# How far GpSimd runs ahead of TensorE when it splits weights

## What was changed

The number of places stays. A new wait stands before the split of a slot: slot s waits until `w_used` is at least s - 1, which is until slot s-2 has been used. For the first two slots of a stage, `direct` unsplit slots just before it are allowed for. It is left out (`ahead`) for the first four slots of four stages: the two query projections, the feed-forward and the delta-rule output projection.

```diff
-RAW, PIECES = 4, 4
+RAW, PIECES, PACE = 4, 4, 2
...
-            def split(t, offset):
+            def split(t, direct, offset, ahead=False):
 
                 for j in range(RAW):
                     pool.wait_ge(w_in[j], t * 16 + 16)
+                    if not ahead:
+                        ge(pool, w_used, t * RAW + (j + 1 - PACE - (direct if j < PACE else 0)))
...
-            def turns(slot, n, offset):
+            def turns(slot, n, direct, offset, ahead=False):
                 t0 = slot // RAW
-                split(t0, offset)
+                split(t0, direct, offset, ahead)
                 if n > RAW:
                     with pool.Fori(t0 + 1, t0 + n // RAW) as t:
-                        split(t, offset)
-            turns(S_LRU[0], 2 * RAW, 8)
-            turns(S_LRU[2], 2 * RAW, 12)
-            turns(S_LOUT, 8, 16)
-            turns(S_Q[0], 16, 20)
-            turns(S_FFN, HALVES * 36, 24)
-            turns(S_GDN, 4 * GH + 8, 28)
-            turns(S_Q[1], S_MOE - S_Q[1], 32)
+                        split(t, 0, offset)
+            turns(S_LRU[0], 2 * RAW, 8, 8)
+            turns(S_LRU[2], 2 * RAW, 4, 12)
+            turns(S_LOUT, 8, 4, 16)
+            turns(S_Q[0], 16, 4, 20, ahead=True)
+            turns(S_FFN, HALVES * 36, 4, 24, ahead=True)
+            turns(S_GDN, 4 * GH, 4, 28)
+            turns(S_GDN + 4 * GH, 8, 0, 28, ahead=True)
+            turns(S_Q[1], S_MOE - S_Q[1], 4, 32, ahead=True)
```

More of the change, by code:

```diff
@@ L489, in _ @@
             with pool.If(over > 0):
-                turns(S_MOE, NE * 36, 32)
+                turns(S_MOE, NE * 36, 0, 32)
             with pool.Else():
```

## The program it belongs to

```python
for i in range(DEPTH):                      # DEPTH = 2
    mix = rglru_mixer(x) if i % 2 == 0 else gdn_mixer(x)   # recurrent block / gated delta rule, 8 heads
    x = layer_norm(alpha * x + mix)
    xa = mem_attention(x, mem_k[i], mem_v[i], wq[i], wo[i])
    x = layer_norm(alpha * x + xa)
    ff = swiglu(x, w_gu, w_down) if i % 2 == 0 else moe_ffn(x, router, w_gu, w_down)  # dense / top 2 of 8
    x = layer_norm(alpha * x + ff)
```

## Baseline

| | |
|---|---|
| time, median of three (range) | 2577.11 us (2575.06 to 2580.68) |
| the profiled execution, own time | 2579.44 us |
| its span in the trace | 2577.6 us |
| TensorE matmul busy | 2329.8 us, 90% |
| VectorE busy | 953.3 us, 37% |
| GpSimd busy | 997.5 us, 39% |
| wait of GpSimd for raw weights | 821.2 us |

### Profiler output for the unedited kernel

How to read it: one execution, slowest core, us unless ns; L and a number is a source line. 1 busy time by engine, 2 the same in 40 slices (tenths; PEclk the granted TensorE clock), 3 DMA queues, 4 the chain that set the end, 5 groups by cost and what they waited for, 6 DMA issues and landing times.

```text
span 2577.6 us, 42579 instructions
## 1 busy us (share of the span) xinstructions
PE 2329.8 (90%) x17174; PEld 2210.0 (86%) x17174; DVE 953.3 (37%) x1485; ACT 541.8 (21%) x1022; POOL 997.5 (39%) x1397
## 2 busy tenths in 40 slices
PE   8979979999999988999999779978599999999993
PEld 8978857899999977888888769948499999999993
DVE  3684433521011258666666655333201000000004
ACT  2342321300001134323332211321200000110103
POOL 4627643798888956333323104813100000000001
PEclk9989999999999999989988889989599999999996
DMA  7324442322222222111221103541456677788884
GB/s 279 98 66 142 163 163 76 98 89 90 82 90 90 88 77 85 46 51 54 59 61 53 39 23 123 189 172 34 152 180 208 191 242 242 232 262 281 282 288 164
DMA packets 98649, 348.09 MB, mean 135 GB/s; under 512 B 13504, under 2 KB 18752, under 8 KB 93616
## 3 DMA queue, kind: packets, MB, share of 16 engines
q1 hardware_dynamic: 73136, 279.08, 33.7%
q10 hardware_dynamic: 19328, 45.18, 5.2%
q0 software_dynamic: 6016, 21.43, 2.3%
HBM read 319.19 MB, written 26.47 MB: 134 GB/s over the span
## 4 chain that ended last, share of the span: by engine, by line
PE 58%; issue 20%; POOL 7%; DVE 6%; DMA 4%; ACT 2%; ACTq 1%; POOLq 0%; DVEq 0%; SPq 0%
PE ps L548 23%; PE ps L1134 14%; PE ps L1149 8%; PE ps L788 6%; POOL wl L470 5%; DMA raw<-weights 3%; POOL wh L466 2%; PE ps L649 1%; PE ps L687 1%; DVE x L1760 1%; PE ps L653 1%; DVE work L1804 1%; DVE work L1896 1%; DVE x L1748 1%; PE ps L1082 1%
## 5 line engine op out<-in xcount | busy, mean ns | idle before, releaser
L466 POOL TENSOR_TENSOR wh<-raw,tab 128x256 fp32r<-128x256 f32 x672 | 430.3, 672 | 821.3 <-DMA raw<-weights 821.2
L470 POOL TENSOR_TENSOR wl<-raw,wh 128x256 fp32r<-128x256 f32 x672 | 540.8, 837 | 0.0
L1134 PE MATMUL ps<-work,raw 128*128 128x128 f32 (+6 forms) x3072 | 423.0, 298 | 12.9 <-DMA raw<-weights 10.7
L1134 PEld LDWEIGHTS ps<-work,raw 128*128 128x128 f32 x3072 | 418.0, 190 | 16.6 <-DVE work L2252 8.3
L548 PE MATMUL ps<-xh,wh 128*128 128x272 f32 x2048 | 300.9, 297 | 46.5 <-ACT xh L1240 12.1
L548 PEld LDWEIGHTS ps<-xh,wh 128*128 128x128 f32 x2048 | 273.3, 193 | 59.1 <-ACT xh L1240 15.8
L548 PE MATMUL ps<-xh,wl 128*128 128x272 f32 x2048 | 306.3, 301 | 0.0
L548 PEld LDWEIGHTS ps<-xh,wl 128*128 128x128 f32 x2048 | 283.5, 199 | 2.4 <-issue 1.6
L548 PE MATMUL ps<-xl,wh 128*128 128x272 f32 x2048 | 284.0, 291 | 0.1
L548 PEld LDWEIGHTS ps<-xl,wh 128*128 128x128 f32 x2048 | 269.4, 191 | 0.4 <-DVE xl L1738 0.4
L517 POOL DMA_DIRECT2D rows_y<-moe_h x8 | 4.3, 538 | 654.3 <-DVE moe_h L2245 654.3
(11 more groups left out here) (378 smaller groups left out, 3039.4 us busy)
## 6 DMA issues: line engine op xcount, KB each, us to landing
raw<-weights SPq DMA_DIRECT2D x488, 512.0 KB, 3.8
moe_h<-cache SPq DMA_DIRECT2D x6, 2048.0 KB, 10.1
moe_h<-cache ACTq DMA_DIRECT2D x4, 2048.0 KB, 17.3
work<-cache SPq DMA_DIRECT2D x4, 2048.0 KB, 8.3
moe_h<-rows_x POOLq DMA_DIRECT2D x14, 512.0 KB, 8.0
rows_x<-lnsq ACTq DMA_DIRECT2D x9, 512.0 KB, 6.8
work<-scratch ACTq DMA_DIRECT2D x16, 272.0 KB, 4.0
work<-cache ACTq DMA_DIRECT2D x2, 2048.0 KB, 9.8
```

The source lines that it names most:

```text
L466: nc.gpsimd.tensor_tensor(flat(h1[:, k0:k1]), flat(r1[:, k0:k1]), one_col, MUL).then_inc(pool_hi, 1)
L470: low = nc.gpsimd.tensor_tensor(flat(l1[:, k0:k1]), flat(r1[:, k0:k1]), flat(h1[:, k0:k1]).bitcast(F), SUB)
L1134: last = mm(ps[:, j // 2, (j % 2) * c:(j % 2 + 1) * c], raw[:, slot % RAW, k, :], M_x[:, r % 2, k, 0:c], start=(k == 0), stop=(k == KT - 1))
```

## Forecast, written ahead of the run

TensorE, busy nine tenths of the span, was taken as the bound: 9 us of stalls against 2 us gained gave 2577 + 7 - 1 for absorbed stalls, 2583 us, range 2571 to 2595.

## Measured

New time over old: 0.9836, so faster.

The changed kernel takes 2536.64 us (median of four runs, 2536.01 to 2536.79) against 2578.89 us for the kernel before beside it (2575.06 to 2582.39). The ratio is 0.9836, 95% interval 0.9819 to 0.9853: 42 us faster.

The account below looks back on a forecast made before the run.

Parts of the forecast that it names:

- Work is neither removed nor added: only lead is lost.: All paced slots: splits, once up to four slots ahead, wait for slot s-2's use; work unchanged; no separate size.
- The shifted collisions in the heads: Delta-rule heads: GpSimd's splits meet VectorE at other moments; counted as nothing either way.
- The way to the other side: TensorE's stalls hide behind the residual's chain, delta-rule heads gain from later splits: 2569 us; chance of faster 0.17.
- 2 us behind the third LayerNorm: Third and fourth delta-rule slots' splits move behind the first slot's use and leave VectorE alone: 2 us gained.
- TensorE's stalls behind just-in-time splits, 9 us: Recurrent output 1.8, attention outputs 3.6, delta-rule output 3.0, recurrent input about 1: late splits stall TensorE, together 9 us.

## Looking back

### Why the prediction was wrong

The prediction was 2583 us, 0.2% slower; measured were 2536.64 us against 2578.89, 1.6% faster. The main cause: in the delta-rule heads GpSimd's splits used to start when weights had landed, some 4 us after TensorE's use of a slot, and so ran into VectorE's steps of the recurrence. TensorE then waited twice for about 2 us in each head, and behind the second wait its granted clock fell to half, the lower of its two levels. With the new wait a split starts at the use itself and is over in time. Four heads went from 71.6 to 63.3 us each, and the delta-rule stage from 686.0 to 655.6 us. With the wait in the heads alone the kernel took 2551.75 us where the kernel before took 2575.17 beside it, and that stage took 655.8 us. The rest of the gain, 9 to 11 us with the wait everywhere but in the heads, comes from the recurrent block and the attentions.

- *"Work is neither removed nor added: only lead is lost."* This is the step that failed. The wait also changes when GpSimd runs relative to VectorE, and both engines' instructions change length with that: VectorE's busy time fell from 953.3 to 914.1 us with no instruction removed. Lead was not what counted in the heads: with the wait in the heads alone and one slot more of lead the kernel took 2551.65 us, the same as with two.
- *The shifted collisions in the heads were put at nothing either way.* They were worth 30.4 us in the two profiled executions and 23 to 27 us by the measured times. The sum left out what stands behind a collision: 1.3 us of VectorE's delay became a TensorE wait of 2.08 instead of 0.79 us, and the next 15.18 us ran at a granted clock of 0.55, where the same work takes 9.30 us at 1.00. With matmuls added in the waits and the splits left where they were, such a head took 65.6 us with the clock at 1.00: 6 of the 8.3 us are the clock. The five heads so filled took 65.6 to 67.3 us, two of them with the clock at 0.97. The Trainium skill, page "TensorE: Matmul & The Clock Gate", section "HAM oscillation — how this bites in real kernels", says of a matmul kernel that waits for data between its bursts that it starts each burst at the half clock again, and puts the cost at half of the throttled time. The trace agrees, if roughly: 0.55 granted over 15.18 us is 13.7 us at half clock, an estimate of 6.8 us by that rule, against 5.9 to 6.0 measured.
- *The way to the other side named the heads, but at 2569 us and by "later" splits.* The place was right, the mechanism only in part. Each slot's split did come later, by about half a head. What counted was the moment in the head, and there the splits came 3.5 to 5 us earlier (42.9 us into a head instead of 47.8 for the last). The clock was in no term.
- *But for 2 us behind the third LayerNorm, GpSimd was costed only as something that VectorE slows.* The reverse stood in the trace of before, on its chain of waits: a VectorE instruction of 16.47 us in the recurrent block, where the others of its kind take 0.58, and a copy of 10.28 us in each attention that takes 0.66 now. All three ended with an unbroken run of GpSimd's splits. With the change they were gone, and the recurrent output started 8.8 us earlier and the attentions' scores 5.5 and 6.9 us earlier in their stages. With the wait everywhere but in the heads, the copies took 0.656 us and the kernel 9 to 11 us less than before.
- *TensorE's stalls behind just-in-time splits, 9 us.* This mechanism was real and of that order, about 13 us in all, but spread otherwise. Recurrent output: 54.2 us before, 55.9 after, +1.7 (forecast 1.8). From the scores to the next LayerNorm: +1.2 and +1.9 (forecast 1.8 each). Delta-rule output, from its first matmul to its LayerNorm: 55.1 to 55.6, +0.5 (forecast 3.0), since its last four slots already came late before, with 0.26 to 0.35 us of TensorE's wait each. Feed-forward: +2.8, of which TensorE's waits for splits make 0.8 (forecast 0). Recurrent input: four new waits for splits, of 1.06, 0.47, 1.82 and 1.73 us, 5.1 together (forecast 1). The recurrent output's 1.7 us came by three waits of 0.31 to 0.36 us among the rest and not by six, so that hit is partly luck.
- *A gain of 2 us behind the third LayerNorm.* It didn't come: from its first matmul to the first delta-rule matmul it is 13.25 us in both traces. Counted from the LayerNorm's first matmul, the first head began after 102.1 us before and after 105.2 us with the change. Moving the two splits away shortened nothing that TensorE waited for there.

One head of the changed kernel bears out the main cause from the other side. In the sixth of the eight heads the last three of six splits are those of the delta-rule output projection, which may run ahead. The last of them meets the recurrence as before, TensorE waits 2.24 us, and that head takes 73.8 us at a granted clock of 0.88 beside 63.3 us for the four heads ahead of it (stretch of that head: length, busy time and count of TensorE's matmuls and weight loads, VectorE, ScalarE, GpSimd, granted clock, share of DMA, GB/s).

```profile
1333.53:1407.33 73.80, 67.28 (x484) 62.86 (x483) 50.12 (x83) 21.09 (x41) 35.62 (x48) 0.88 0.18 53
```

What stays open: the split between collision and clock is not constant. In the kernel with the wait everywhere but in the heads, five heads took 66.7 to 73.2 us in one run, the longer ones at the lower granted clock, though TensorE's two waits were about 2 us in the shortest and the longest alike. Why the clock fell for longer in some is not shown. So the 42 us belong in part to how the kernel before happened to run: against its median of 2575.17 us in 15 later runs the changed kernel is 39 us faster. The two parts measured alone, 23 to 27 us and 9 to 11 us, come to 32 to 38. Holding back one split of four in each head, meant to price the single worst collision, gave no gain (ratio 1.0012), because the splits behind it bunched into a run of 15 us; that price was not measured.

### What to carry to other kernels

When a helper engine is slowed down or held back, ask first whom it stops disturbing and at which phase of the repeated step it will now run; look in the trace for instructions of a neighbour that are many times longer than others of the same line. A wait of TensorE on a chain that repeats costs more than its own length when the granted clock falls behind it: read the clock over the stretch that follows, not over the whole kernel. Pace a bulk producer evenly and tie its start to the consumer's use of a slot; here long unbroken runs cost more than the lost lead, and a single held-back piece that bunched the rest gave nothing.

### What the runs showed of the hardware

- Some VectorE instructions were held out not for one GpSimd instruction (a piece takes 0.6 to 0.7 us) but to the end of a back-to-back run: a convolution tap took 16.47 us instead of 0.58, a copy 10.28 us instead of 0.66, and two instructions of 1.49 us together took 7.18. The Trainium skill, page "SBUF — State Buffer", section "Who interferes with whom", says that where VectorE, in a mode that uses two ports, meets GpSimd, the engine that issues first keeps the shared ports for its whole instruction and the other blocks. The trace agrees that one can block, and differs on how long; no run here shows in which mode these instructions ran.
- The form of the VectorE instruction made no difference to that: a two-source tap took 16.57 us and a two-source copy 10.39 us in the same places.
- The hold-out doesn't always happen. In the changed kernel the tap began 1.07 us behind the start of a run of two splits (117.17 to 130.66) and took 1.00 us, and the two engines went on side by side. The two splits took 13.5 us, where two took 10.1 undisturbed, and the tap and the three instructions behind it 4.4 us instead of 3.0. What decides between the two was not found.
- Two TensorE waits of 2 us within 20 us were followed by 13.7 us at half clock in five heads of the kernel before (granted clock 0.90 over a head). In the kernel with the wait everywhere but in the heads, such waits (1.89 and 2.01 us) were followed by less in one head (0.97 over 66.7 us). In four heads of the changed kernel, with waits of 0.6 to 0.8 us, the clock stayed at 1.00.
